# Moving the store of turned probability rows from the GpSimd queue to the SyncE queue in a one-core decoder layer

## The diff under test

The store of the turned units is issued by SyncE instead of GpSimd. SyncE issues unit u of a head at step s + 4 + u of the pair (s is 8 for the first head and 13 for the second), behind that step's weight load, and behind the loads of past values and the spreading of a row in step 12, and behind the store of `v` in step 14. The semaphores that count the landed stores are the two of `mov_in[8]` and `mov_in[9]` instead of `y_st[0]` and `y_st[1]`; the later users of both count from other starting values.

```diff
-OUT_ST = (Y_ST * 4 * SENT, Y_ST * 2 * SENT, 0)
+OUT_ST = (0, 0, 0)
...
+        p_st = [mov_in[8], mov_in[9]]
...
+        def mov_count(i):
+
+            return 32 + {8: Y_ST * 4 * SENT, 9: Y_ST * 2 * SENT}.get(i, 0)
...
+            def send_turned(pr, h, u):
+
+                sp.wait_ge(p_turned, 6 * pr + 3 * h + u + 1)
+                rows = p_dram[6 * pr + 3 * h + u, 0:UNIT_N[u]].rearrange("(b c) q -> c b q", c=SQ)
+                for a in range(SQS):
+                    own = slice(SQ * a, SQ * a + SQ)
+                    sp.dma_start(rows[:, :, own], turn_slot(u)[own, :].rearrange(
+                        "p (b r) -> p b r", r=SQ)).then_inc(p_st[TURN_SLOT[u]], 16)
...
+                    for h in range(2):
+                        if p is not FINAL and p.s[h] + 4 <= j < p.s[h] + 7:
+                            send_turned(pr, h, j - p.s[h] - 4)
...
-                            pe.wait_ge(mov_in[k], 32)
+                            pe.wait_ge(mov_in[k], mov_count(k))
...
-                act.wait_ge(y_st[TURN_SLOT[u]], Y_ST * (turns_sent(pr, h, u) + 1))
+                act.wait_ge(p_st[TURN_SLOT[u]], Y_ST * (turns_sent(pr, h, u) + 1))
...
                 send_k_row(pr)
-                if pr < SENT:
-                    for u in range(3):
-                        send_turned(pr, 0, u)
                 if pr > 0:
                     send_split(pr - 1 + PAIRS)
                 send_v_row(pr)
                 send_u(pr)
-                if pr < SENT:
-                    for u in range(3):
-                        send_turned(pr, 1, u)
...
-                    dve.wait_ge(y_st[TURN_SLOT[u]], Y_ST * turns_sent(pr, h, u))
+                    dve.wait_ge(p_st[TURN_SLOT[u]], Y_ST * turns_sent(pr, h, u))
```

More of the change, by code:

```diff
@@ L1558, in send_u @@
                     pool.dma_start(psp_out[:, cols], u_sq[hi - HIST:hi, 0:SQ]).then_inc(up_st, 16)
[L1560 to L1567, removed]
             for pr in range(PAIRS):
```

## The program it belongs to

```python
z = jnp.einsum('btd,de->bte', h, w_in)          # 2048 -> 6144: pool, gates, q, k, v
...
s = jnp.where(valid[:, None], s + bias[None], -jnp.inf)
m = jnp.max(s, axis=-1, keepdims=True)
p = jnp.exp(s - m)
den = jnp.sum(p, axis=-1)
o = jnp.einsum('brnhqk,brnkhe->brnqhe', p, vv) / den_t[..., None]
...
return jnp.einsum('btm,md->btd', mix, w_out)
```

## Baseline

| what | value |
|---|---|
| median of 3 runs | 824.59 us (823.01 to 824.87) |
| profiled execution, own time | 821.09 us |
| its span | 819.3 us |
| TensorE busy | 807.1 us, 99% |
| VectorE busy | 627.4 us, 77% |
| ScalarE busy | 398.9 us, 49% |
| GpSimd busy | 203.2 us, 25% |
| queue q1 (SyncE's loads and stores) | 239784 packets, 118.97 MB, 53.7% |
| queue q0 (GpSimd's) | 12672 packets, 20.59 MB, 9.9% |
| granted clock, mean | 0.996 |

### Profiler output for the unedited kernel

One profiled execution on the slowest core, in us unless ns is written; L12 is line 12 of the kernel. 1 busy time (PEld: TensorE's weight loads), 2 busy tenths in 40 slices (PEclk: granted clock), 3 DMA queues, 4 the chain that ended last, 5 costly groups with the idle time before them and its releaser, 6 DMA issues.

```text
span 819.3 us, 17483 instructions
## 1 busy us (share of the span) xinstructions
PE 807.1 (99%) x6625; PEld 802.6 (98%) x6625; DVE 627.4 (77%) x1347; ACT 398.9 (49%) x875; POOL 203.2 (25%) x340
## 2 busy tenths in 40 slices
PE   9999999999999999999999999999999999999995
PEld 8999999999999999999999999999999999999994
DVE  4657895897589778958885897689888886777765
ACT  4745435533554454345435533553465345555554
POOL 2103502520360045014402610450000131222220
PEclk9999999999999999999999999999999999999998
DMA  8569647856774696578558756884668567766565
GB/s 297 142 173 232 168 125 171 231 144 168 188 208 122 163 233 169 152 175 228 152 141 186 204 147 182 193 214 123 172 195 272 156 181 203 207 184 174 150 180 218
DMA packets 271499, 150.04 MB, mean 183 GB/s; under 512 B 44448, under 2 KB 261472, under 8 KB 271392
## 3 DMA queue, kind: packets, MB, share of 16 engines
q1 hardware_dynamic: 239784, 118.97, 53.7%
q0 software_dynamic: 12672, 20.59, 9.9%
q10 hardware_dynamic: 18960, 9.38, 4.0%
HBM read 119.49 MB, written 28.27 MB: 180 GB/s over the span
## 4 chain that ended last, share of the span: by engine, by line
PE 87%; DVE 6%; DMA 3%; issue 1%; ACT 1%; SPq 1%; POOL 1%; DVEq 0%; ACTq 0%
PE pj L889 64%; PE pj L1048 13%; PE ps_s L946 1%; PE ps_s L948 1%; PE ps_o L977 1%; PE ps_o L975 1%; DMA out<-arena 1%; PE ps_o L889 1%; DVE w_lo L1624 1%; PE ps_t L995 1%; PE ps_s L995 1%; PE ps_s L889 1%; PE ps_s L827 1%; DVE arena L1755 1%; DMA w_raw<-in_w_out 0%
## 5 line engine op out<-in xcount | busy, mean ns | idle before, releaser
L889 PE MATMUL pj<-mov_hi,w_hi 128*128 128x260 f32 (+1 forms) x1632 | 332.1, 285 | 0.3 <-DVE mov_lo L1645 0.3
L889 PE MATMUL pj<-mov_hi,w_lo 128*128 128x260 f32 (+1 forms) x1632 | 328.3, 283 | 0.0
L889 PE MATMUL pj<-mov_lo,w_hi 128*128 128x260 f32 (+1 forms) x1632 | 327.8, 282 | 0.0
L889 PEld LDWEIGHTS pj<-mov_hi,w_hi 128*128 128x128 f32 x1632 | 252.7, 189 | 2.1 <-issue 0.6
L889 PEld LDWEIGHTS pj<-mov_lo,w_hi 128*128 128x128 f32 x1632 | 251.4, 188 | 0.0
L889 PEld LDWEIGHTS pj<-mov_hi,w_lo 128*128 128x128 f32 x1632 | 251.4, 188 | 0.0
L1148 ACT ACTIVATE w_hi<-w_raw 128x640 fp32r<-128x640 f32 (+1 forms) x157 | 121.4, 773 | 228.5 <-PE pj L889 159.3
L1624 DVE TENSOR_TENSOR w_lo<-w_raw,w_hi 128x640 fp32r<-128x640 f32 (+1 forms) x157 | 135.5, 863 | 62.7 <-ACT w_hi L1148 62.3
L1566 POOL DMA_DIRECT2D p_scratch<-extra x168 | 104.8, 631 | 82.4 <-DVE extra L1727 79.9
L1597 POOL DMA_DIRECT2D y_scratch<-arena x56 | 37.6, 678 | 110.5 <-DVE arena L2209 81.3
L1540 POOL DMA_DIRECT2D out<-arena x8 | 4.6, 569 | 213.0 <-DMA arena<-arena 213.0
(11 more groups left out here) (275 smaller groups left out, 1295.3 us busy)
## 6 DMA issues: line engine op xcount, KB each, us to landing
w_raw<-in_w_in SPq DMA_DIRECT2D x96, 320.0 KB, 4.1
w_raw<-in_w_in SPq DMA_DIRECT2D x48, 384.0 KB, 4.5
arena<-in_cache_k_win SPq DMA_DIRECT2D x16, 384.0 KB
arena<-in_cache_v_win SPq DMA_DIRECT2D x16, 384.0 KB
p_scratch<-extra POOLq DMA_DIRECT2D x112, 48.0 KB, 3.3
w_raw<-in_w_out SPq DMA_DIRECT2D x26, 192.0 KB, 3.0
arena<-in_cache_k_win SPq DMA_DIRECT2D x8, 512.0 KB
arena<-in_cache_v_win SPq DMA_DIRECT2D x8, 512.0 KB
```

What stands on the lines that cost most here:

```text
L889: mm = pe.matmul(dst[h][:, 0:own.stop - own.start], w, m[:, k, own], start=(k == 0 and i == 0), stop=(c == 2 and k == KT - 1 and i == 2))
```

## Timing with the edit

Run time went up by 2.3%.

With the change the kernel takes 843.8 us (median of four runs, 840.2 to 848.2), against 823.8 us for the kernel before (median of four). The ratio is 1.0231, with a 95% interval of 1.0199 to 1.0264: slower by 2.3%. The profiled execution took 842.6 us, its span is 840.8 us, and the mean granted clock is 0.989 where it was 0.996.

What follows compares the result with a forecast made beforehand. The prediction took TensorE to bound the kernel where the change acts. Seven pairs at 3.2 us of stall, 22 us, cut to 20 us, gave 824.6 + 20 = 844.6 us; it predicted 844 us, range 827 to 862 us.

Steps and rivals of the forecast that it cites:

- TensorE bound, nothing to win: In the 420 us of heads TensorE is busy for 420.00 us, so taking work from GpSimd or ScalarE cannot shorten it.
- The second head does no harm: Second head's stores on SyncE: no harm, since SyncE has room there and GpSimd sent those stores late.
- The place behind the row-spreading DMAs, and VectorE's wait: Step 12, first head: unit 0, issued behind four DMAs, lands at about 304.0 us; VectorE's turn of unit 2 waits some 7 us.
- What TensorE would wait for: Weight split behind VectorE's turn of unit 2: ends at about 309 us, slack 3.9 us, so TensorE stalls about 3.2 us.
- The sum: Seven pairs at 3.2 us of TensorE stall are 22 us, taken down to 20 us on top of 824.6 us.
- Units 1 and 2 priced at nothing: Later units and weight loads also slip, but behind a TensorE that is late already, so nothing was added.
- Less full queues in other pairs: Over the seven pairs: a little taken from 22 us, leaving 20 us, because not every pair's queue is as full.

## Review

### Why the prediction was right in its time and wrong in a step

**The main cause.** The first head's three store units leave late from SyncE: 12.3, 10.2 and 5.5 us after their turns began, where GpSimd had them out in 3.3 to 3.6 us. VectorE (turn of unit 2, in the slot of unit 0) and ScalarE (loading the units back) stop in their lists for them. VectorE's stop of 27.5 us over the seven pairs delays the low part of the second head's keys, for which TensorE, with no idle time to spare here, then waits 15.5 us. TensorE's busy time grew by 6.3 us besides, about 3.6 us of it by a lower granted clock (an estimate). The span grew by 21.5 us. That the late leaving is the cause was shown from both sides: with the first head's stores back on GpSimd and the second head's left on SyncE the kernel took 822.3 us (0.9981 of before); with all stores on GpSimd but the first head's held back until past values had landed it took 868.5 us (1.0538).

**TensorE bound, nothing to win.** Right. GpSimd's busy time fell from 203.2 to 98.9 us for no gain.

**The second head does no harm.** Right: moved alone it gives 0.9981 of the time before (0.9965 to 0.9997).

**The place behind the row-spreading DMAs, and VectorE's wait.** The chain up to VectorE was right: the late unit 0 holds the turn of unit 2. The forecast was a wait of 7 us per pair, from the fourth pair; that pair showed 6.84 us, but the seven together 27.5 us, 3.9 us each. The one pair that was read is the worst.

**What TensorE would wait for.** This step failed. The prediction named the weight split behind the turn, with 3.9 us of slack. TensorE waited instead for the low part of the second head's keys, which VectorE makes between the turn and that split and which is wanted earlier. In the kernel before it was done at 299.63 us and wanted at 301.33 us, a slack of 1.7 us, and in each of the seven pairs TensorE's stall was VectorE's wait less 1.7 us: 15.5 us in all, 2.2 us each, where 3.2 us each was forecast. With the forecast's 3.9 us of slack the same waits would stall TensorE for only some 4 us in all (an estimate: three of the seven waits, of 4.6, 6.8 and 4.3 us, exceed 3.9 us). Only the consumer furthest down the list had been priced, not each one behind the held instruction. Nor is the one named by the trace a limit by itself: with the keys' low part made ahead of the turn the kernel still took 843.0 us.

**What came on top of the waits.** The sum had 22 us of stalls, less 2 us, and nothing else. Measured were 15.5 us of waits and 6.3 us more busy time of TensorE (807.1 to 813.4 us for the same matmuls). The lower of the two clock levels was granted for 6.8 us from within the fourth pair's stall of 5.1 us on, and for 3.4 us from 1.3 us after the seventh pair's stall of 2.6 us; over the 4 us behind the fourth pair's stall the granted clock was 0.52. The Trainium skill, page "TensorE: Matmul & The Clock Gate", section "HAM oscillation — how this bites in real kernels", tells that waits between bursts of matmuls drop the engine to the lower clock; the trace agrees, with that 0.52. The clock accounts for about 3.6 of the 6.3 us (an estimate: TensorE was at work for 7.2 us of those stretches); the rest is open.

**The total.** A wait at VectorE's turn taken too long (7 us, measured 3.9 us), a slack taken too long (3.9 us, measured 1.7 us) and a missing term of 6.3 us cancelled. So the exact total (844 forecast, 843.8 measured) is luck, while its sign and the way through the shared slot are not.

**Units 1 and 2 priced at nothing.** Right only as a sum with unit 0: stored alone from SyncE they bring the kernel to 836.3 and 842.1 us (825.4 us before on that chip), and TensorE's largest wait is then at the value product; unit 0 alone brings it to 852.5 us (826.9 us before). They hide behind each other, as the prediction said, but they are not free, and putting unit 0 first in its step won nothing (845.6 us).

**Less full queues in other pairs.** This small deduction of 2 us had the right sign. What fills SyncE's queue in that stretch is open in part: taking the row (839.3 us), the values (846.2 us) or both (852.2 us) out of SyncE's list did not make the stores leave in time: the last issue of unit 0 still ended 10.0, 11.2 and 10.3 us after its turn began.

### What to carry to other kernels

Before a store moves to another queue, measure how long after its data are ready it will leave and have landed, not how long it takes: here the median time from issue to landing went from 3.4 to 3.1 us, while unit 0 of the first head left 12.3 instead of 3.3 us after its turn began and had landed 13.7 instead of 8.6 us after it. Then list every instruction that stands behind the wait in each held engine's list, and price the first that the bound engine wants; fixing that one alone can uncover the next, as it did here. A free engine with an idle queue, as GpSimd was here for the first head, was worth more here for a small urgent store than the queue that carries the bulk.

### What the runs showed of the hardware that was not expected

A queue can be shut out by another. With the past values issued by GpSimd, SyncE issued a weight load of 384 KB at 297.3 to 297.6 us, and its queue moved no packet until 302.0 us, while GpSimd's moved 0.76 MB in 241 packets from 296 to 301 us and had the DMA engines for 89.9% of that time. The weight load took 14.4 us to land, where the median is 4.0 us in the changed kernel, and the four small stores behind it took 10.3 us to issue. The Trainium skill, page "DMA: Bandwidth & Descriptors", section "Queues, rings and completion order", states that each DMA engine takes turns between the queues that have work for it, a packet at a time; by that rule SyncE's queue would have moved packets in that stretch if the load's work had reached the engines. This trace shows none moved and does not show when the work reached them.

The same bytes can be very different numbers of packets: the 9.2 MB of stores were 5,376 packets on GpSimd's queue and 74,368 on SyncE's.

The length of a stall alone did not tell whether the clock would fall: after the seventh pair's 2.6 us the lower level was granted for 3.4 us, and after the first pair's 2.9 us it was not granted at all.

Two parts of a change can cost more apart than together: unit 0 alone 852.5 us (26 us above before), the other two alone 836.3 and 842.1 us (some 14 us above), all three with the second head's 843.8 us (20 us above).
